# Where the MLP's gate vectors are spread over the tokens, in a Hymba-style layer with an adaLN-gated MLP

### Which function is being tuned?

```python
mod = (jax.nn.silu(c) @ w_ada + b_ada)[:, None, :]
sh1, sc1, g1, sh2, sc2, g2 = jnp.split(mod, N_MOD, axis=-1)
...
m, gla_new, conv_new = mixer(h, gla_state, conv_state, w_in, w_gate_up, b_gate, gla_norm_g, w_conv, w_out)
x = x + g1 * m
h = rmsnorm(x, norm2_g) * (1 + sc2) + sh2
f = jnp.square(jax.nn.relu(h @ w_up)) @ w_down
x = x + g2 * f
```

### Which lines change?

The four `sel` of the MLP's gate leave their place between the last `out` of the mixer and the first `down`. One of them follows the `up` of each of the units 5, 6, 7 and 8, ahead of the `down` of that place. Instead of bank 0, each takes the next bank of the ring of four that the `up` fills go round. On ScalarE each copy stands after the relu of the same unit.

```diff
+SEL_IN = {5: (10, 0), 6: (10, 1), 7: (11, 0), 8: (11, 1)}
...
         if u == 3:
             yield "out", LAST
-            for j in (10, 11):
-                yield "sel", (j, 0)
-                yield "sel", (j, 1)
+        if u in SEL_IN:
+            yield "sel", SEL_IN[u]
         yield "down", u - LAG
...
         elif what == "sel":
-            use(("sel", i), 0)
+            use(("sel", i), 0 if i[0] < 10 else next_up())
...
             yield "oT", LAST
-            for j in (10, 11):
-                yield "sel", (j, 0)
-                yield "sel", (j, 1)
             for u in range(4, NU + LAG + 1):
                 if u < NU:
                     yield "relu", u
+                if u in SEL_IN:
+                    yield "sel", SEL_IN[u]
```

### What did one profiled run look like?

One profiled execution on the slowest core, in us unless ns is written; L12 is line 12 of the kernel. 1 busy time (PEld: TensorE's weight loads), 2 busy tenths in 40 slices (PEclk: granted clock), 3 DMA queues, 4 the chain that ended last, 5 costly groups with the idle time before them and its releaser, 6 DMA issues.

```text
span 919.7 us, 19944 instructions; the slowest of 8 cores (912.5 to 919.7 us)
## 1 busy us (share of the span) xinstructions
PE 828.0 (90%) x7386; PEld 575.9 (63%) x7386; DVE 367.5 (40%) x747; ACT 305.0 (33%) x798; POOL 258.2 (28%) x282
## 2 busy tenths in 40 slices
PE   0157799998999999997999999999999999999995
PEld 0145377766667777674466666666666666666663
DVE  0013245546546555562144325253242533435132
ACT  2003254563255456532222223232232322322121
POOL 4112245665566566462002003020010201002021
PEclk9999799999899999998899999999999999999998
DMA  9999418543386381169950202002020010201010
GB/s 174 195 170 170 77 47 213 137 112 93 70 209 137 79 184 66 48 137 189 173 127 1 92 1 93 1 24 70 1 92 1 28 66 1 92 1 47 1 43 29
DMA packets 16983, 80.28 MB, mean 87 GB/s; under 512 B 2020, under 2 KB 2804, under 8 KB 12152
## 3 DMA queue, kind: packets, MB, share of 16 engines
q0 software_dynamic: 5184, 37.78, 24.0%
q1 hardware_dynamic: 11704, 41.21, 13.6%
HBM read 96.65 MB, written 20.12 MB: 127 GB/s over the span
## 4 chain that ended last, share of the span: by engine, by line
PE 86%; DMA 6%; issue 2%; DVE 2%; ACT 2%; POOL 1%; another core or an unknown queue 1%; POOLq 0%; ACTq 0%; DVEq 0%
PE pb L396 53%; PE pb L561 26%; DMA wmix<-w_in_C 4%; DMA wpre<-w_ada 2%; PE pb L424 2%; PE pb L430 1%; PE pb L456 1%; DVE h2T L880 0%; PE pb L475 0%; PE pb L494 0%; PE pb L522 0%; PE pb L488 0%; PE pb L504 0%; PE pb L490 0%
## 5 line engine op out<-in xcount | busy, mean ns | idle before, releaser
L396 PE MATMUL pb<-hT,wmix 128*128 128x128 bf16 (+1 forms) x2312 | 147.9, 226 | 19.6 <-DMA wmix<-w_in_H 5.6
L1209 POOL TENSOR_TENSOR xr<-xr,tmpG 128x512 f32<-128x512 f32 x34 | 42.1, 1266 | 429.7 <-DVE tmpG L1001 429.7
L396 PEld LDWEIGHTS pb<-hT,wmix 128*128 128x128 bf16 (+1 forms) x2312 | 138.1, 101 | 27.2 <-issue 23.9
L396 PE MATMUL pb<-h2T,wpre 128*128 128x256 bf16 (+1 forms) x1152 | 126.5, 269 | 0.1
L396 PE MATMUL pb<-h2T,wmix 128*128 128x256 bf16 (+1 forms) x1152 | 124.8, 267 | 0.0
L396 PEld LDWEIGHTS pb<-h2T,wpre 128*128 128x128 bf16 x1152 | 108.2, 99 | 19.7 <-issue 0.6
L396 PEld LDWEIGHTS pb<-h2T,wmix 128*128 128x128 bf16 x1152 | 107.7, 98 | 19.4
L740 ACT ACTIVATE er<-pb 128x512 f32<-128x512 f32 x68 | 40.6, 597 | 236.5 <-PE pb L396 236.5
L1154 POOL TENSOR_TENSOR xr<-xr,tmpG 128x512 f32<-128x512 f32 x34 | 43.0, 1264 | 120.9 <-DVE tmpG L902 120.7
L740 ACT ACTIVATE u_p<-pb 128x512 f32<-128x512 f32 x68 | 40.6, 597 | 83.4 <-PE pb L396 83.4
L396 PE MATMUL pb<-wmix,hT 128*128 128x512 bf16 x272 | 68.0, 396 | 0.0
(11 more groups left out here) (153 smaller groups left out, 1130.9 us busy)
## 6 DMA issues: line engine op xcount, KB each, us to landing
wpre<-w_ada POOLq DMA_DIRECT2D x12, 1024.0 KB, 12.7
x_spill<-xr SPq DMA_DIRECT2D x17, 512.0 KB, 2.7
xr<-x_spill SPq DMA_DIRECT2D x17, 512.0 KB, 4.2
xr<-xp SPq DMA_DIRECT2D x16, 512.0 KB, 3.8
yp<-xr SPq DMA_DIRECT2D x16, 512.0 KB, 3.1
wpre<-w_up POOLq DMA_DIRECT2D x4, 1024.0 KB, 11.1
wmix<-w_up POOLq DMA_DIRECT2D x4, 1024.0 KB, 22.0
wmix<-w_down POOLq DMA_DIRECT2D x4, 1024.0 KB, 23.2
```

Source lines behind the costliest of these rows:

```text
L396: m = pe.matmul(out, lhsT=lhsT(kc), rhs=rhs(kc), start=(kc == 0), stop=(kc == nk - 1))
L1209: pool.tensor_tensor(out=x[:, half * 512:(half + 1) * 512], in0=x[:, half * 512:(half + 1) * 512], in1=tmpG[:, half * 512:(half + 1) * 512 ...
```

### How fast was the old version?

| what | value |
|---|---|
| time, median of 3 runs | 922.42 us (922.06 to 924.04) |
| time of the profiled execution, slowest core | 921.25 us |
| its span on the profiled core (core 1) | 919.7 us |
| spans of the eight cores | 912.5 to 919.7 us |
| TensorE matmul busy | 828.0 us, 90% of the span |
| VectorE, ScalarE, GpSimd busy | 367.5, 305.0, 258.2 us |
| share of the chain that ended last: TensorE | 86% |
| all 8 `sel` matmuls, 16 records | 181 to 333 ns per weight load, 587 to 1217 ns per matmul |

### Did it help?

New time over old: 0.9937, so faster.

The kernel takes 916.78 us after the change (median of 6 runs, 914.75 to 919.10), against 922.43 us before in the same runs (920.80 to 924.04). The ratio is 0.9937, 95% interval 0.9918 to 0.9957: 5.65 us or 0.6% faster.

The account below looks back on a forecast made before the run. TensorE was taken to bound the kernel; 11.45 us saved behind the mixer, less a 0.3 us wait and 4.5 us for the moved selections, gives 6.65 us gained: 915.8 us forecast, range 913.8 to 919.5.

Parts of the forecast that it names:

- TensorE bounds the kernel here, and stops behind the mixer only for the bank: Behind the mixer, TensorE was said to stop only where the four selections share one bank; nothing later takes the gain back.
- A wait of about 0.3 us for VectorE ahead of the first `down`: After the last output projection, the down's second bank comes free only when VectorE has ended; estimated cost 0.3 us.
- The selections come back at the full clock, 4 x 1.12 = 4.5 us: Among units 5 to 8 TensorE is full, so the selections' matmul time counts: 4.5 us, or 8.2 at the lower clock.
- ScalarE's copies are not waited for in the ring: In units 5 to 8 the ring of four banks leaves several us before a bank is used again.
- 11.45 us go from behind the mixer: Gain claimed between first selection and first down, 10.15 us, plus 1.3 us from the slow first down.
- the sum of 6.65 us: Net gain forecast for the kernel: 11.45 - 0.3 - 4.5 us; about 3 us if selections run at the lower clock.
- The rival, that each float32 selection takes the clock to a half: In units 5 to 8, following down and up slow too: 36 us against 11 saved, about 947 us; chance of slower 0.04.

### Why was the prediction right?

The main cause first: before the change the four selections (the small float32 matmuls of `sel`) used one PSUM bank in turn, and TensorE waited three times, on core 5 for 1.05 to 1.16 us each, for ScalarE to empty it; the granted clock fell to 0.50 (core 1), 1.2 GHz, in that stretch, and the last selection (2.04 us where the first took 1.12) and the first `down`, the second matmul of the MLP (5.07 us on core 5 where the next took 3.62), ran slow. With the selections left out the kernel took 911.62 us, and the stretch from behind the mixer's last projection to the `down` of unit 6 (the MLP goes through 72 units, 0 to 71) takes 43.02 us; with them it took 53.09 us before (median of the cores) and 47.58 us after. Their cost fell from 10.07 to 4.56 us, and the kernel from 922.43 to 916.78 us.

That the waits for the one bank are the main cause, and not the old place as such, is shown by doing each part of the change alone. With the selections in the old place but in four banks the kernel took 916.21 us, ratio 0.9933 (0.9916 to 0.9950), where the whole change has 0.9937 (0.9918 to 0.9957). In the new place but in the one bank it took 918.17 us, ratio 0.9953 (0.9933 to 0.9972): one of the four still waits, 1.45 us, on six of the eight cores the clock falls behind it, and the stretch is 50.72 us there, 3.1 us over the whole change and 2.4 us under before. So the place brings a part of the gain alone, since it too takes waits away, and four banks alone bring as much as the whole. The prediction credited the gain to the move; that the banks would do without it, it did not say.

Point by point:

- *TensorE bounds the kernel here, and stops behind the mixer only for the bank.* Right: the gain passed to the end undiminished, 5.51 us in the stretch against 5.65 us in the kernel.
- *A wait of about 0.3 us for VectorE ahead of the first `down`.* Right: 0.22 us of idle time in the record, and some 0.4 us in all: from its start to that of the `up` behind it the first `down` takes 438.43 - 434.59 = 3.84 us, the second 445.37 - 441.92 = 3.45 us.
- *The selections come back at the full clock, 4 x 1.12 = 4.5 us.* Right: 4.56 us, from the kernel without them.
- *ScalarE's copies are not waited for in the ring.* Right: no selection has idle time ahead of it that ends with a copy.
- *11.45 us go from behind the mixer.* The term that was mis-sized. It was read from core 1, where the clock fell during the second selection already (1.76, 2.04 and 2.04 us). On core 5, one of the six cores on which it fell in the third (there 1.09, 1.46 and 2.04 us), 441.69 - 432.79 = 8.90 us and 5.07 - 3.62 = 1.45 us of the slow `down` went, 10.35 us. So the sum of 6.65 us fits core 1 (54.10 - 47.58 = 6.52 us) and is 1 us too large for the median core. It is not that core 1 was the slowest of its execution: core 3, the fastest (912.5 us), has the same 54.10 us. On these two cores alone the mixer's last projection, just ahead, ran at the full clock (3.61 us, against 4.8 to 5.3 us on the six others), and the clock fell a selection earlier.
- *The rival, that each float32 selection takes the clock to a half.* It did not come: singly placed, all 32 selections of the eight cores took 1.12 us. The prediction had no row that ruled it out, only a small chance for it. And a fall of the clock behind selections without idle time does exist: with all four in a row behind the `up` of unit 5 (914.67 us in one run), with no idle time between them or just ahead, the clock fell on two cores of eight, the next `down` taking 5.31 us for 3.63.

What each cause of the clock's fall is worth is not settled. In the profiled executions it fell within the selections on all eight cores before, and on four with the selections in the same place but without the waits; behind a row of selections in the MLP, with no idle time, it fell on two. Which cores it hits goes with what the clock did just before: in the old place with four banks it fell on the four cores whose projection had run at the full clock, and with the row behind the `up` of unit 5 on the two whose projection had not. Why is open, and no run varied the length of the wait, the float32 type or the 18 rows by themselves.

The Trainium skill, on the page "TensorE: Matmul & The Clock Gate", section "A second HAM failure mode: psum-queue depth-cycling", says that matmul groups which cycle through PSUM banks can leave small idle times that let the clock swing between its two levels. This case's trace before agrees on the small idle times: three waits of 1.05 to 1.16 us, and a clock of 0.65 in the stretch of core 5 that holds the last two. It differs on where they come from: here one bank was used again and again, and going round four banks took the waits away.

### What carries over to other kernels?

Where a chain of small matmuls goes through one PSUM bank, count the wait for the copy each time, and then look at the granted clock behind it: here the three waits were some 3.3 us, and with the clock the loss was 10.07 - 4.56 = 5.5 us. Give such matmuls free banks first; that alone took the kernel to 916.21 us, and moving them into a busy stretch as well, 916.78 us, brought no more that could be measured. When a gain is sized from the page of one core, read the same rows on several cores: a term with the clock in it can differ from core to core, here by 1.0 us of the stretch between the core that was read (54.10 us) and the median (53.09 us).

### What did the runs show of the hardware that was not expected?

A row of four float32 selections (18 rows, 512 columns) can be followed by a fall of TensorE's granted clock though the engine has no idle time, on some cores and not on others: with all four behind the `up` of unit 5 it was 0.67 in the stretch behind them on core 1, and 1.00 on core 0 of the same execution.

A selection costs 1.14 us between bf16 matmuls (4.56 us for four, against the kernel without them) and 0.91 us in a row of its kind (3.63 us for four), so about 0.2 us is the price of standing alone. What it goes to, the runs do not show.
